# A two-layer decoder trunk on one core: gate products one unit later, the next layer's w_in read and rounded under the last expert pair, small rows queued behind w_in's first part

### What does this kernel compute?

```python
for l in range(DEPTH):
    hn = rms_norm(h, attn_norm[l])
    z = split_in(hn @ w_in[l])                       # 1024 x 2652
    # four mixers: compressed + selected + window attention (A), forgetting (B),
    # top-k keys (C), sliding window with sinks (D), each gives o_i of width 256
    h = h + w_out( sum_i sigmoid(hn @ w_gate[l, i]) * (o_i @ w_branch[l, i]) )
    h = h + hier_moe(rms_norm(h), ...)               # 64 experts, 2 chosen for each token
out = rms_norm(h, final_norm)
```

### Which lines change?

- Mixer units: from unit 2 on, each gate product comes one unit later; unit 2 takes the second compression product in place of a gate product, and the steps that follow from it come one unit later too. The pieces of gate item 4 are rounded in units 1 and 2, one in each, and no longer right after the gate product of item 3.
- Layer's end: `gate_up` of the last pair comes after `turn_hidden` and both `give_back` of the pair before, and both layers have this.
- Next layer's w_in: pieces 0 and 1 are loaded once the products of the pair before the last have used up their slot, then 3, then 2; the small weights come behind them. ScalarE rounds pieces 0 and 1, and VectorE makes the rest of piece 0, before the layer ends.
- Layer's start: the small rows are waited for, transposed and broadcast only after the first w_in item. In the first layer they are queued behind w_in's first two pieces, and ScalarE squares a tile of h right after it has rounded that tile of hn.
- In the expert overflow branch (not taken with these inputs) the slots are 4 and 1, so that the pieces are not overwritten.

```diff
-T_USE = (["pe"] + [("hn", t, g) for t in range(NT) for g in range(2)] + [("src", i) for i in range(5)]
+T_USE = ([("hn", t, g) for t in range(NT) for g in range(2)] + ["pe"] + [("src", i) for i in range(5)]
-                + ["cmph"] * (u == 2)
+                + ["cmph"] * (u == 3)
-G_USE = (["bc"] + [("z", n) for n in WIN] + ["cum", ("idx", 0), ("idx", 1), "kvc", ("cmph", 0), "cumb"]
-         + [("s", u) for u in range(3)] + [("cmph", 1)] + [("s", u) for u in range(3, 5)] + ["cmpo"]
-         + [("s", u) for u in range(5, len(UNITS))] + [("mg", *k) for k in MG]
+G_USE = ([("z", 0), "bc"] + [("z", n) for n in WIN[1:]] + ["cum", ("idx", 0), ("idx", 1), "kvc", ("cmph", 0), "cumb"]
+         + [("s", u) for u in range(4)] + [("cmph", 1)] + [("s", u) for u in range(4, 6)] + ["cmpo"]
+         + [("s", u) for u in range(6, len(UNITS))] + [("mg", *k) for k in MG]
...
-        a_hi = [over(f"a_hi{i}", "ring", [P, 2048], skip=8192 * (NRAW + i)) for i in range(NHI)]
+        a_hi = [over(f"a_hi{i}", "ring", [P, 2048], skip=8192 * (NRAW + (0, 2, 3, 1)[i])) for i in range(NHI)]
...
             xt = A["x"][0].rearrange("(t p) d -> p t d", p=P)
             sp.dma_start(h[:, 0, :], xt[:, 0, :]).then_inc(s_pre["x0"], 16)
             sp.dma_start(cst[:, 0:N_FIRST], A["consts"][:, 0:N_FIRST]).then_inc(s_pre["c1"], 16)
+            load_rows(sp, 0, ROWS[0:1], s_pre["c1"])
             sp.dma_start(h[:, 1, :], xt[:, 1, :]).then_inc(s_pre["x1"], 16)
-            load_rows(sp, 0, ROWS[0:1])
-            load_piece(sp, 0, 0, s_next[0])
+            for i in range(2):
+                load_piece(sp, i, 0, s_next[i])
             load_rows(sp, 0, ROWS[1:])
-            load_piece(sp, 1, 0, s_next[1])
             sp.dma_start(cst[:, N_FIRST:], A["consts"][:, N_FIRST:]).then_inc(s_pre["c2"], 16)
             for t in range(NT):
                 sp.dma_start(posi[:, t:t + 1], A["positions"][0:1, t * P:(t + 1) * P].rearrange("a p -> p a")
...
+                if l + 1 < DEPTH:
+                    sp.wait_ge(s_clear, l + 1)
+                    sp.wait_ge(S["gu"], E // 2 - 1)
+                    for i in range(2):
+                        load_piece(sp, i, l + 1, s_next[i])
+                    sp.wait_ge(S["gu"], E // 2)
+                    load_piece(sp, 3, l + 1, s_next[3])
+                    sp.wait_ge(S["down"], E // 2 - 1)
+                    load_piece(sp, 2, l + 1, s_next[2])
...
                             for d in range(2):
                                 load_expert(E + b + d, e[d], part)
                     sp.wait_ge(S["down"], (E + MORE) // 2)
+                    sp.wait_ge(S["share"], 2 * (NQUAD + MORE // 4))
                 if l + 1 < DEPTH:
-                    sp.wait_ge(s_clear, l + 1)
                     sp.wait_ge(S["share"], 2 * NQUAD)
-                    sp.wait_ge(S["down"], E // 2 - 2)
                     load_small2(sp, l + 1)
-                    sp.wait_ge(S["gu"], E // 2)
-                    load_piece(sp, 3, l + 1, s_next[3])
-                    sp.wait_ge(S["down"], E // 2 - 1)
-                    for i in range(3):
-                        load_piece(sp, i, l + 1, s_next[i])
             def tensor(pe):
                 def transposes(name, ins):
...
                     return m
-                pe.wait_ge(s_next_small, 128 * (l + 1))
-                transposes("pe", [pe_in[:, j, :] for j in range(2)] + [pe_in[0:KC, 2, :]])
                 for t in range(NT):
                     h_ready(pe, l, t)
                     for q in range(2):
                         transposes(("hn", t, q), [h[:, t, k:D:KC] for k in range(4 * q, 4 * q + 4)])
-                    if not t:
-                        g = G_use(pe, "bc")
-                        pe.matmul(g[:, 0, 0:80], ones[0:1, :], row[0:1, :], start=True, stop=True).then_inc(S["g"], 1)
-
                 for n in WIN:
                     g = G_use(pe, ("z", n))
                     for t in range(NT):
                         m = hn_times(("win", n), t, g[:, t, 0:width(("win", n))])
                     m.then_inc(S["g"], 1)
+                    if not n:
+                        pe.wait_ge(s_next_small, SMALL_AT[l])
+                        transposes("pe", [pe_in[:, j, :] for j in range(2)] + [pe_in[0:KC, 2, :]])
+                        g = G_use(pe, "bc")
+                        pe.matmul(g[:, 0, 0:80], ones[0:1, :], row[0:1, :], start=True, stop=True).then_inc(S["g"], 1)
                 def head_T(name, t=None):
                     a = tr[:, TSLOT[name], :]
...
                     else:
                         branches(0)
                     kt = unit_pt(u)
-                    gate_units(1)
-                    if u == 1:
+                    if u == 2:
                         compress(1)
-                    if u == 2:
+                    else:
+                        gate_units(1)
+                    if u == 3:
                         pe.wait_ge(S["gelu"], 1)
                         transposes("cmph", [gx[:, P * j:P * (j + 1)] for j in range(2)])
-                    if u == 3:
+                    if u == 4:
                         compressed()
                     for i in O_AT.get(u, []):
                         o_T(i)
...
                 def experts(first, last):
                     gate_up(2 * first)
-                    for n in range(2 * first, 2 * last):
-                        if n + 1 < 2 * last:
-                            gate_up(n + 1)
+                    for n in range(2 * first, 2 * last - 2):
+                        gate_up(n + 1)
                         turn_hidden(n)
                         if n >= 2 * first + 2:
                             give_back(n // 2 - 1, n % 2)
                         down(n)
+                    turn_hidden(2 * last - 2)
+                    for t in range(NT):
+                        give_back(last - 2, t)
+                    gate_up(2 * last - 1)
+                    down(2 * last - 2)
+                    turn_hidden(2 * last - 1)
+                    down(2 * last - 1)
                     if last == NQUAD and l + 1 < DEPTH:
                         pe.wait_ge(s_clear, l + 1)
                     for t in range(NT):
...
                         act.wait_ge(S["gate"], gate_at[0] + 1)
                         act.activation(gt[:, t, i // 2, 512 * (i % 2):512 * (i % 2) + 512], psA[:, :], ACT.Tanh,
                                        scale=half_rstd1[:, t:t + 1]).then_inc(S["gate_out"], 1)
-                        if not t and i != 1:
+                        if not t and i not in (1, 3):
                             due.append(NZ + i + 1)
                         gate_at[0] += 1
-                def round_piece(q):
+                def round_piece(q, l=l):
                     if q >= len(SPLIT):
                         return
...
                         round_piece(2 * i + half)
                 act.activation(spare, ones[:, 0:1], ACT.Sqrt)
-                T_out("pe", peT[:, :], CMP_LEN + KC)
-                round_piece(0)
+                if not l:
+                    round_piece(0)
                 for t in range(NT):
                     for q in range(2):
                         act.wait_ge(S["hnt"], 2 * t + q + 1)
                         act.activation(hn_hi[:, 4 * q:4 * q + 4, t * P:(t + 1) * P],
                                        hnT[:, 4 * q:4 * q + 4, t * P:(t + 1) * P], ACT.Copy).then_inc(S["nhi"], 1)
-                    if not t:
+                    if not l and not t:
                         round_piece(1)
-                for t in range(NT):
-                    h_ready(act, l, t)
                     act.activation(hn[:, t, :], h[:, t, :], ACT.Square, accum_out=ss[:, t:t + 1]).then_inc(S["ss"], 1)
                 for i, n in enumerate(WIN):
                     if not i:
...
                     for t in range(NT):
                         m = act.activation(z[:, t, WZ * n:WZ * n + c], g[:, t, 0:c], ACT.Copy, scale=rstd1[:, t:t + 1])
                     m.then_inc(done, 1)
+                    if not i:
+                        T_out("pe", peT[:, :], CMP_LEN + KC)
                 gate_units(1)
                 for i in range(2):
...
                         T_out(("p", u, i), ptb[0:wp, 512 * i:512 * (i + 1)], 512, wp)
                     for i in O_AT.get(u, []):
                         T_out(("o", i), oT[:, i].rearrange("p c t -> p (c t)"))
-                    if u == 2:
+                    if u == 3:
                         act.wait_ge(S["gelu_b"], 1)
                         act.activation(gb, gb, ACT.Tanh, scale=GELU_C).then_inc(S["gelu_th"], 1)
                     if u + 1 < NU:
                         exps(u + 1)
-                    gate_units(1)
-                    if u == 2:
+                    if u != 2:
+                        gate_units(1)
+                    if u in (1, 2):
+                        round_piece(2 * (NZ + 4) + u - 1)
+                    if u == 3:
```

(87 more changed lines are left out.)

### What does the profiler show before the change?

One profiled execution on the slowest core, in us unless ns is written; L12 is line 12 of the kernel. 1 busy time (PEld: TensorE's weight loads), 2 busy tenths in 40 slices (PEclk: granted clock), 3 DMA queues, 4 the chain that ended last, 5 costly groups with the idle time before them and its releaser, 6 DMA issues.

```text
span 1563.3 us, 16637 instructions
## 1 busy us (share of the span) xinstructions
PE 1431.8 (92%) x6370; PEld 722.4 (46%) x6370; DVE 542.1 (35%) x1012; ACT 422.2 (27%) x821; POOL 11.7 (1%) x22
## 2 busy tenths in 40 slices
PE   6998999899998898889989989998999899898987
PEld 5976875732222222222279768757222222222222
DVE  4654767731111111111157456587211111111112
ACT  4654543221111111111145545422111111111111
POOL 0100000000000000000001000000000000000000
PEclk9999999899999999999989999998999999999999
DMA  6545233799999999999925443537999999999994
GB/s 210 193 165 207 88 122 135 301 386 420 421 420 420 419 420 420 420 421 420 366 97 200 162 162 108 188 140 295 395 420 421 421 420 420 421 420 420 421 420 181
DMA packets 107945, 488.80 MB, mean 313 GB/s; under 512 B 14594, under 2 KB 35154, under 8 KB 58707
## 3 DMA queue, kind: packets, MB, share of 16 engines
q1 hardware_dynamic: 107858, 487.65, 78.0%
HBM read 486.57 MB, written 1.05 MB: 312 GB/s over the span
## 4 chain that ended last, share of the span: by engine, by line
PE 43%; SPq 39%; DVE 6%; DMA 6%; ACT 3%; issue 2%; ACTq 0%; DVEq 0%
SPq L605 26%; SPq L610 13%; PE psA L687 8%; PE psA L1047 8%; PE psG L687 7%; DMA ew<-in_moe_w_up 5%; PE psT L1080 4%; PE psG L897 4%; PE psG L948 3%; PE psG L1093 2%; PE psO L878 2%; DVE a_lo L1452 1%; PE psT L657 1%; PE psG L1023 1%; PE psT L851 1%
## 5 line engine op out<-in xcount | busy, mean ns | idle before, releaser
L1047 PE MATMUL psA<-ew,xe 128*32 128x512 f32 x2048 | 476.6, 624 | 68.6 <-DMA ew<-in_moe_w_up 61.0
L1047 PEld LDWEIGHTS psA<-ew,xe 128*32 128x32 f32 x2048 | 140.1, 114 | 402.5 <-issue 398.5
L1080 PE MATMUL psT<-ew,ptb 128*32 128x512 f32 x1024 | 232.1, 595 | 1.5 <-ACT ptb L1345 1.5
L1888 DVE SCALAR_TENSOR_TENSOR ptb<-ptb,psA 64x256 f32<-64x256 f32 x64 | 26.8, 419 | 478.2 <-ACT ptb L1339 478.2
L1452 DVE TENSOR_TENSOR a_lo<-ring,a_hi 128x2048 fp32r<-128x2048 f32 (+2 forms) x56 | 120.2, 2167 | 78.9 <-ACT a_hi L1156 78.7
L1900 DVE COPY ysb<-psT 64x512 f32<-64x512 f32 x64 | 44.1, 689 | 288.3 <-PE psT L1080 288.3
L1339 ACT ACTIVATE ptb<-psA 64x256 f32<-64x256 f32 x64 | 24.2, 378 | 433.8 <-PE psA L1047 433.8
L1080 PEld LDWEIGHTS psT<-ew,ptb 128*32 128x32 f32 x1024 | 54.0, 109 | 167.6 <-issue 165.5
L1093 PE MATMUL psG<-ysb,share 128*128 128x512 f32 x256 | 126.4, 617 | 1.8 <-DVE ysb L1900 1.8
L1355 ACT ACTIVATE ysb<-psT 64x512 f32<-64x512 f32 x64 | 37.9, 592 | 326.2 <-PE psT L1080 321.0
L1156 ACT ACTIVATE a_hi<-ring 128x2048 fp32r<-128x2048 f32 (+2 forms) x56 | 100.0, 1808 | 44.0 <-DMA ring<-in_w_gate 27.9
(11 more groups left out here) (285 smaller groups left out, 1305.2 us busy)
## 6 DMA issues: line engine op xcount, KB each, us to landing
ew<-in_moe_w_gate SPq DMA_DIRECT2D x128, 1024.0 KB, 26.3
ew<-in_moe_w_up SPq DMA_DIRECT2D x128, 1024.0 KB, 26.7
ew<-in_moe_w_down SPq DMA_DIRECT2D x128, 1024.0 KB, 26.7
ring<-in_w_gate SPq DMA_DIRECT2D x32, 1024.0 KB, 5.4
ring<-in_w_in SPq DMA_DIRECT2D x20, 884.0 KB, 4.8
ring<-in_w_branch SPq DMA_DIRECT2D x8, 1024.0 KB, 5.0
ring<-in_w_out SPq DMA_DIRECT2D x8, 1024.0 KB, 10.8
ring<-in_nsa_w_k SPq DMA_DIRECT2D x4, 1024.0 KB, 5.5
```

The lines of the kernel that those rows point to most:

```text
L1047: m = pe.matmul(psA[lo:lo + CAP, :], xe[:, h, x, c, :], w[x][:, :, c, :], start=(c == 0), stop=(c == KC - 1))
L1080: m = pe.matmul(psY[lo:lo + CAP, f, :], hidT[:, h, j, CAP * x:CAP * (x + 1)], w[x][:, j, 512 * f:512 * f + 512], start=(j == 0), stop=(j = ...
```

### What were the times without the change?

| | before |
|---|---|
| time, median of 3 (lowest, highest) | 1562.68 us (1561.5, 1564.94) |
| profiled execution, its own time | 1565.24 us |
| its span | 1563.3 us |
| TensorE busy | 1431.8 us, 92% |
| VectorE busy | 542.1 us, 35% |
| ScalarE busy | 422.2 us, 27% |
| DMA moved | 488.80 MB, mean 313 GB/s |
| mean granted TensorE clock | 0.961 of full speed |

### What was predicted before the run?

TensorE was taken to pace the mixers and the weight stream, about 420 GB/s, the experts. Savings of 4 + 10.3 + 6.3 + 4.6 - 2 = 23.2 us from 1562.7 gave 1539.5 us, range 1530 to 1550.

### What happened to the run time?

Change in run time: +0.88%.

| | time, median of 4 | ratio to the kernel before, 95% interval |
|---|---|---|
| before | 1563.12 us (1561.5 to 1564.94) | |
| after | 1578.05 us (1574.45 to 1579.84) | 1.0088, 1.0071 to 1.0105 |

The change makes the kernel 14.9 us slower. The page of the kernel after: span, busy time, the slices of 39 us, and the three groups of gate products.

A forecast was written before the change was run, and what follows sets the result against it.

The forecast's parts named there:

- moving the gate products one unit later: Mixer units: rounding a gate later and putting compression in a gate product's place removes both layers' stalls, 5.4 + 4.9 us.
- The first layer's start: Kernel start: TensorE needs only the constants and one gain, not the last small row at 10.9 us; saves 4 us.
- the bank: w_in products, each layer: PSUM bank order makes the second item wait for the first one's eviction, costing about 1 us.
- The experts' tail: Give-back products moved ahead of the last gate/up product, under its transfer: about 3.4 us per layer, first returning about 0.5.
- The layer boundary: Between layers: preparing the rounded rest earlier saves TensorE's 3.6 us wait at 797.10 and about 1 us before it.
- The case against: w_in beside the last down weights delays them and the boundary; shifted gates stall late units: 1568 us; slower 0.02.

### Why was the prediction wrong?

The kernel was forecast at 1539.5 us, 23 us faster, and is at 1578.05, 14.9 us slower.

**The step that failed: moving the gate products one unit later was expected only to remove stalls, 5.4 and 4.9 us.** It did remove them: TensorE had waited 5.5 us in the first layer and 5.0 in the second for an eviction that ScalarE made only after a w_gate transfer had landed, and its value product now starts without a wait. But it changed what else falls into the same unit. VectorE makes the two rests of a gate item (4.5 us) behind every second gate product. Before, these were the even units, and the odd ones had the top-k passes of VectorE (3 to 5 us); a gate product left out in unit 2 put both into the same odd units. Then up to 9 us of VectorE work stand ahead of the mask and maximum of a later unit, the exponentials follow late, and TensorE waits up to 6.8 us for them. In the units of the first layer its waits for exponentials rise from 3.0 to 12.4 us, and a new one of 4.9 us for the compression's eviction comes with them, while the 5.5 us behind the transfer vanish: 8.5 us become 17.3, and in the second layer 6.7 become 17.2. The units take 12.4 and 14.8 us longer, which outweighs all that was gained elsewhere.

**This collision is the main cause of the measured outcome.** With only the four top-k passes moved to the even units, and everything else of the change kept, the kernel took 1554.0 us instead of 1578.05: 24.0 us from an order on VectorE. The same move in the kernel before, which makes a collision there, took 1577.2 us instead of 1563.2; the one trace of it, of its fastest execution at 1572.35 us, shows 8.2 us of this in the units. With the old schedule of the units and the rest of the change kept it took 1548.3 us. So the new schedule costs 29.8 us, 24.0 of them by the collision. In the traces this is 23.9 of 26.7 us in the units. Two waits are left there in each layer once the passes are moved, 2.65 us ahead of unit 3, behind the unit without a gate product, and 4.3 us behind rests that stand ahead of a wide mask, against the 5 us that the schedule saves. What makes the rest of the other 5.8 us stays open; no run takes its parts from each other.

**Part of the loss is the clock.** The granted clock of the late units fell from 0.95 to 0.89 of 2.4 GHz, with matmuls at nearly half speed after the long waits. Over the units of both layers TensorE's idle time rose from 19.2 to 38.9 us, and its busy time, with the same products, from 293.6 to 301.3 us: 19.6 us more of waiting and 7.7 us of slower products make up the loss of the units. The Trainium skill, in "TensorE: Matmul & The Clock Gate", Part 1, says that the array's clock has two states, 1.2 and 2.4 GHz, chosen by how busy the array has been; the trace agrees, with groups of four equal gate matmuls at 1.17 us and, after the wait of 6.8 us, at 2.05. The prediction counted no clock in the units.

**The first layer's start was forecast at 4 us less about 1 for the bank, and gave 2.4.** TensorE does begin at 5.4 us and not at 10.9, but the first piece of w_in lands at 11.0 and the products start at 13.4 instead of 15.4. The term was too large because of this landing, whose time had only been estimated.

**The experts' tail was forecast at 3.4 us in each layer, less 0.5 in the first, and gave about 1.4.** The premise was that the give-back products would move under a transfer that TensorE waits for. The trace of before showed otherwise: the last gate/up product had waited only 0.33 us for its weights, so hardly anything could hide there. The 4 us of give-back are still paid, ahead of that product and not behind it. What is gained comes from something the prediction did not name. From the down product before the last two to the last give-back of the first layer, the same 93 matmuls take 22.3 us and not 23.7; TensorE's idle time is not shorter (1.9 us, before 1.3), but its busy time is, 20.4 us and not 22.4. With no give-back between them, the last down product but one begins at 778.06, 1.9 us before the end of the last gate/up product, and runs beside it.

**The layer boundary was forecast at 4.6 us, less 1 for the bank, and gave 7.7.** The 3.6 us wait for a rounded rest is gone as forecast, and the bank costs 0.7 us here as in the first layer. Between the last give-back and the end of the w_in products TensorE's idle time falls by 3.2 us (6.0 to 2.8), and its busy time by 4.4 (69.3 to 64.9) for the same products. That is the clock again: from 790 to 810 us it is 1.00 where it was 0.82 to 0.84.

**The order of the sum.** All parts outside the units gain 13.0 us in the traces and 14.9 us by the run with the old schedule; the forecast for them was 13 us (4 + 6.3 + 4.6 - 2). The total was lost by the one term that was taken as a gain of 10.3 us and is a loss of 27. The case against had named "new stalls in the late units", at 1568 us and together with a delay of the boundary that did not come; a slower kernel was given 2 in 100.

**What VectorE's order costs could have been counted.** The Trainium skill, in "VectorE: DVE Perf Modes", section "The TRN2 errata", gives (N + 151) / 0.96 ns for an addition of two fp32 tensors of N columns. For 2048 columns that is 2291 ns, and the trace agrees with 2292 for a rest. A top-k pass over 256 columns takes about 1 us for each pair of MAX8 and MATCH_REPLACE8, four pairs in a unit. Both stood in the trace of before, in different units.

### What carries over to other kernels?

When a repeating step is moved by one place, list for every engine which other steps of period two (or three) now fall into the same round; a share of 34% says nothing about such a round. Ask of a moved step what its followers on the other engines displace, not only whether its own wait goes. And before moving work under a wait, read that wait's own length: here it was 0.33 us for 4 us of work.

### What was not expected of the hardware?

The same group of four gate matmuls takes 1.17 us in a dense stretch and 2.05 us after a wait of 6.8 us, and the same is seen after waits of 2.65 us (1.90 us for four) and 2.93 us (2.06). From the transposes behind the wait to the fourth group of gate matmuls, TensorE took 1.6 us longer than in a dense stretch after the wait of 2.65 us, 2.7 us longer after that of 2.93, and 2.1 us longer after that of 6.8. So a wait of 3 us was charged to TensorE nearly twice, and the longer wait did not cost more clock than the shorter. The reverse showed at the boundary, where the change that closed a 3.6 us wait gave 7.7 us in all, 4.4 of them in faster products.
